# Feed-forward matmuls whose moving operand and PSUM bank are addressed backwards in odd units

## The edit

`tile` takes one more argument, `turn`. Where it is -1, the 512 columns and the extra columns of the moving operand, and the columns of the bank that they are written to, are both addressed with a step of -1. The same product lands in the same place of the bank. It is -1 in `in` units with odd `c` and in `down` units with odd `cb`, and 1 in the others. `first_unit` (`c` = 0) isn't touched.

```diff
-            def tile(s, half, parts, extra, at, spare=None):
+            def tile(s, half, parts, extra, at, spare, turn):
...
-                    m = nc.tensor.matmul(bank[3 * s + half], w, r[:, 0:LAT], start=i == 0, stop=i == n - 1)
+                    m = nc.tensor.matmul(bank[3 * s + half][:, ::turn], w, r[:, 0:LAT][:, ::turn], start=i == 0, stop=i == n - 1)
...
-                        m = nc.tensor.matmul(bank[3 * s + 2][:, 256 * half:256 * half + extra], w,
-                                             r[:, at:at + extra], start=i == 0, stop=i == n - 1)
+                        m = nc.tensor.matmul(bank[3 * s + 2][:, 256 * half:256 * half + extra][:, ::turn], w,
+                                             r[:, at:at + extra][:, ::turn], start=i == 0, stop=i == n - 1)
...
-                            tile(s, half, exact(w, h1, KC, P * half), extra, H1_CTX, (g_full, 1) if extra and c + half == 1 else None)
+                            tile(s, half, exact(w, h1, KC, P * half), extra, H1_CTX, (g_full, 1) if extra and c + half == 1 else None, -1 if c % 2 else 1)
...
-                            tile(s, j, exact(w, hid, hi - lo, P * j, (g_hid, FC * layer + lo) if cb + j == 0 else None), extra, HID_CTX)
+                            tile(s, j, exact(w, hid, hi - lo, P * j, (g_hid, FC * layer + lo) if cb + j == 0 else None), extra, HID_CTX,
+                                 None, -1 if cb % 2 else 1)
```

## The computation

```python
D_MODEL, SEQ, CTX_LEN, DEPTH = 1024, 512, 256, 2
D_FF = -(-8 * D_MODEL // (3 * 256)) * 256          # 2816

def swiglu(h, w_in, w_out):
    gate, up = jnp.split(h @ w_in, 2, axis=-1)
    return (jax.nn.silu(gate) * up) @ w_out

for i in range(DEPTH):
    ...
    x = x + g2 * swiglu(modulate(rms_norm(x, norm_gain[i, 1]), sh2, sc2), ffn_w_in[i], ffn_w_out[i])
    if need_ctx:                                    # layer 0 alone
        ...
        ctx = ctx + cg2 * swiglu(modulate(rms_norm(ctx, norm_gain[i, 1]), csh2, csc2), ffn_w_in[i], ffn_w_out[i])
```

## Where the time went without the edit

| | before |
|---|---|
| median of three runs | 2473.73 us |
| the profiled execution | 2474.97 us, its span 2472.9 us |
| TensorE matmul busy | 2402.8 us, 97% of the span |
| TensorE weight load busy | 2008.6 us, 81% |
| VectorE, ScalarE, GpSimd busy | 52%, 36%, 15% |
| mean granted TensorE clock | 0.994 of full speed |
| TensorE share of the chain that ended last | 59% |

### Its profile

How to read it: one execution, slowest core, us unless ns; L and a number is a source line. 1 busy time by engine, 2 the same in 40 slices (tenths; PEclk the granted TensorE clock), 3 DMA queues, 4 the chain that set the end, 5 groups by cost and what they waited for, 6 DMA issues and landing times.

```text
span 2472.9 us, 34710 instructions
## 1 busy us (share of the span) xinstructions
PE 2402.8 (97%) x14354; PEld 2008.6 (81%) x14354; DVE 1297.1 (52%) x2101; ACT 880.1 (36%) x1499; POOL 375.3 (15%) x301
## 2 busy tenths in 40 slices
PE   7999999999999999999999999999999999999999
PEld 6678888888887777656888887988989878877788
DVE  3775625543535776785333336366565445554433
ACT  4332111211224544434222224364545333444422
POOL 0210000000014444501000001143343410000000
PEclk9999999999999999999999999999999999999999
DMA  9734334334321111112333332221222121121222
GB/s 325 202 101 120 120 110 129 120 120 119 107 64 35 52 51 35 35 51 69 97 91 102 98 90 86 69 69 52 69 69 80 58 69 52 52 69 52 80 91 111
DMA packets 252744, 220.79 MB, mean 89 GB/s; under 512 B 7480, under 2 KB 243443, under 8 KB 252204
## 3 DMA queue, kind: packets, MB, share of 16 engines
q1 hardware_dynamic: 249072, 217.92, 29.0%
q10 hardware_dynamic: 3260, 0.58, 0.1%
q0 software_dynamic: 256, 0.07, 0.0%
HBM read 214.26 MB, written 6.29 MB: 89 GB/s over the span
## 4 chain that ended last, share of the span: by engine, by line
PE 59%; ACT 3%; DVE 3%; issue 2%; POOL 1%; DVEq 0%; ACTq 0%; POOLq 0%
PE two L688 10%; PE bank L1357 5%; PE bank L1548 4%; PE bank L688 4%; PE bank L1353 3%; PE bank L1334 3%; PE two L1288 3%; PE bank L1529 2%; PE bank L1054 2%; PE two L1159 2%; PE bank L1185 2%; PE two L1568 2%; PE bank L1024 1%; PE bank L1036 1%; PE two L1300 1%
## 5 line engine op out<-in xcount | busy, mean ns | idle before, releaser
L2573 DVE TENSOR_TENSOR wL<-ring,wH 128x512 fp32r<-128x512 f32 x224 | 181.9, 827 | 225.2 <-ACT wH L1843 225.0
L1834 ACT ACTIVATE wH<-ring 128x2048 fp32r<-128x2048 f32 (+1 forms) x80 | 149.2, 1864 | 270.9 <-PE bank L693 72.9
L2562 DVE TENSOR_TENSOR wL<-ring,wH 128x2048 fp32r<-128x2048 f32 (+1 forms) x80 | 178.9, 2236 | 81.2 <-ACT wH L1834 80.9
L688 PE MATMUL two<-h1H,wH 128*128 128x512 f32 x496 | 195.2, 394 | 0.0
L688 PE MATMUL two<-h1H,wL 128*128 128x512 f32 x496 | 193.4, 390 | 0.0
L688 PE MATMUL two<-h1L,wH 128*128 128x512 f32 x496 | 193.2, 390 | 0.0
L1843 ACT ACTIVATE wH<-ring 128x512 fp32r<-128x512 f32 x224 | 133.6, 623 | 58.5 <-PE bank L1334 21.0
L1913 ACT ACTIVATE gateS<-two 128x512 f32<-128x512 f32 x44 | 26.3, 598 | 330.0 <-PE bank L693 141.8
L2666 DVE SCALAR_TENSOR_TENSOR xT<-two,ada,xT 128x512 f32<-128x512 f32 (+1 forms) x48 | 30.6, 680 | 184.9 <-PE bank L693 65.7
L1357 PE MATMUL bank<-unH,wH 128*128 128x272 f32 (+1 forms) x368 | 112.0, 304 | 3.8 <-ACT cin L2104 2.1
L688 PEld LDWEIGHTS two<-h1H,wH 128*128 128x128 f32 x496 | 93.1, 188 | 20.5 <-issue 1.2
(11 more groups left out here) (646 smaller groups left out, 6963.2 us busy)
## 6 DMA issues: line engine op xcount, KB each, us to landing
ring<-in_ffn_w_in SPq DMA_DIRECT2D x88, 512.0 KB, 5.1
ring<-in_w_in SPq DMA_DIRECT2D x40, 1024.0 KB, 5.2
ring<-in_w_ada SPq DMA_DIRECT2D x32, 1024.0 KB, 5.2
ring<-in_ffn_w_out SPq DMA_DIRECT2D x16, 1024.0 KB, 5.2
early<-in_w_ada SPq DMA_DIRECT2D x12, 1024.0 KB, 12.0
ring<-in_diff_w_in SPq DMA_DIRECT2D x12, 1024.0 KB, 5.2
ring<-in_w_proj_ssd SPq DMA_DIRECT2D x8, 1024.0 KB, 5.0
ring<-in_ffn_w_out SPq DMA_DIRECT2D x8, 768.0 KB, 4.6
```

Source lines behind the costliest of these rows:

```text
L688: m = nc.tensor.matmul(bank[3 * s + half], w, r[:, 0:LAT], start=i == 0, stop=i == n - 1)
L1834: nc.scalar.activation(hi, raw, ACT.Copy).then_inc(w_hi, 1)
L2562: nc.vector.tensor_tensor(lo, raw, hi.bitcast(F32), ALU.subtract).then_inc(w_lo, 1)
L2573: nc.vector.tensor_tensor(lo, raw, hi.bitcast(F32), ALU.subtract).then_inc(q_lo, 1)
```

## Forecast, written ahead of the run

The prediction took gapless TensorE matmuls to bound the feed-forward stages; with backward columns costing the same, 0 us was added, giving 2474 us. The range was 2469 to 2905 us, its upper end set by a possible 342 + 86 = 428 us.

## On the chip

The edit hardly moved the run time (+0.45%).

| | before | after |
|---|---|---|
| median of six runs each | 2472.15 us (2470.07 to 2475.1) | 2483.4 us (2481.29 to 2485.68) |
| ratio, with its 95% interval | | 1.0045 (1.0032 to 1.0058) |
| the profiled execution, its span | 2474.97 us, 2472.9 us | 2481.29 us, 2479.2 us |
| first tile behind layer 0's `first_unit` to the chain's first long piece behind that stage (24 matmuls of the attention) | 172.80 to 801.94: 629.14 us | 173.44 to 806.52: 633.08 us |
| from there to layer 1's first tile behind `first_unit` | 801.94 to 1151.31: 349.37 us | 806.52 to 1155.91: 349.39 us |

The kernel became slower by 0.45%; the interval of the ratio doesn't reach 1. The two feed-forward stages grew by 3.94 and 5.59 us, and the stretch between them didn't change. The granted clock was 1.00 in both stages, before and after.

The account below looks back on a forecast made before the run.

Parts of the forecast that it names:

- the likeliest case: Whole kernel: time stays within 0.2% of before, at 2474 us; chance 0.5.
- what bounds the kernel: Feed-forward stages: TensorE sets the time, its 512-column matmuls running without a gap at full clock, one every 227 ns.
- nothing could be gained: Feed-forward stages: no instruction is removed and no reader of a bank can start earlier; chance of faster 0.04.
- if a backward column costs the same, the sum is 0 us: Turned feed-forward matmuls: a backward column costs 0.42 ns like a forward one, so 0 us is added, giving 2474 us.
- the slower case: Turned feed-forward matmuls: backward columns cost more than forward ones, up to 428 us in all; chance 0.46.
- VectorE's backward reads of PSUM: VectorE's additions: 255 columns take 473 ns backward, 483 ns forward, cited as support for an equal column price.
- A backward column takes two slots instead of one: Turned feed-forward matmuls: if TensorE combines neighbouring columns only when ascending, 428 us are added, giving 2902 us.
- one price per column for both widths: Turned feed-forward matmuls, slower side: 0.216 us more for each over 512 columns, 0.108 us over 256; 342 + 86 us.

## Review

### Why the prediction missed the likeliest case, and held with its range

**The main cause.** In these fp32r matmuls over 512 columns TensorE reads its moving operand more slowly when it walks down through memory: 24 matmuls over 512 columns take 5.60 us instead of 5.44, 6.7 ns more for each. With the read alone turned, the kernel took 1.0035 (1.0024 to 1.0047) times the time before; with the write alone turned, 1.0000 (0.9990 to 1.0009). When both went backwards only inside groups of 4 columns, with the groups ascending, it took 0.9996 (0.9987 to 1.0006). The traces agree: the feed-forward of the second layer, 348.18 us before and 353.77 us after, took 353.77 us with the read alone turned, 348.17 us with the write alone and 348.17 us with the groups of 4. So the price belongs to the descending order of the read over stretches longer than 4 columns, and not to the step of -1 between neighbours.

**The sum.** Layer 1 has 792 such matmuls: 792 x 6.7 ns = 5.3 us, where its tiles grew by 5.6 us in the trace; the other 0.3 us lie in the 16 forward halves that follow a backward one, 5.46 instead of 5.44 us each. Layer 0 has as many backward matmuls, but its stage grew by 3.9 us only. There the same 792 matmuls already took 181.96 us before, 229.7 ns each, and 186.05 us after, so 5.2 ns more each, 4.1 us; the rest of that stretch took a little less. Together the two stages grew by 9.5 us, or 0.38% of 2472 us; the six runs of each kernel gave 11 us, with an interval from 0.32 to 0.58%.

**Right: what bounds the kernel, and that nothing could be gained.** TensorE works through these tiles without a gap before and after, so each nanosecond per matmul lands in the total. Forward tiles kept their 5.44 us (5.46 us behind a backward one), and the 349.4 us between the two feed-forward stages stayed.

**Wrong: the step "if a backward column costs the same, the sum is 0 us", taken as the likeliest case.** It doesn't cost the same, and the 0.45% fell into the slower case, which had a chance of 0.46 against 0.5 for no change. The evidence for it was VectorE's backward reads of PSUM, 473 ns for 255 columns against 483 forwards. The prediction itself said that this bounds little, since VectorE spends 1.9 ns on a column and TensorE 0.42. It was also another memory: what turned out to be slow is a read of SBUF. In PSUM, going backwards is indeed free for TensorE's writes as well.

**Wrong: the size on the slower side.** "A backward column takes two slots instead of one" was priced at 428 us. Spread over 512 columns the measured 6.7 ns are 0.013 ns a column, a thirtieth of a slot of 0.42 ns. So the direction on that side was right, its mechanism was not: a read at half the rate turned up, but for another order. With every second column read first, then the others, 24 matmuls took 10.88 us instead of 5.44. The range, 2469 to 2905 us, held 2483.4 us only because it reached up to this price that never came due.

**Wrong: one price per column for both widths.** The sum charged 256-column matmuls half of what 512-column ones pay. They pay nothing that the trace shows: 24 of them take 2.87 us in either direction in layer 0. In a kernel whose second layer cut the matmuls to other widths, a backward one cost 6.5 ns more at 512 columns, 3.3 to 4.6 ns from 496 down to 384, 1.9 at 352, 0.0 at 320 and 1.7 at 288.

**The Trainium skill beside the measurements.** The Trainium skill, Advanced Engine Details and Errata, section SBUF Cachelines, says that SBUF has lines of 16 bytes and that at least two hits on a line are needed to hide the access. If two hits are also enough, a backward read, with four fp32 columns to a line, is free, and so is a read of every second column. Here the first costs 6.7 ns per 512 columns and the second doubles the time, so for these reads the measurements decide against that. The Trainium skill, on the same page, section PSUM Cachelines, says that two neighbouring elements should lie together for best throughput. The backward write keeps them together, and the trace agrees: 5.44 us for 24, as forwards.

**What stays open.** Why the price changes with the width as it does, with nothing at 320 columns and 1.7 ns at 288, why it is smaller in layer 0, and where in a matmul the 6.7 ns fall. Nor is the order settled in full: descending groups of 4 and of 16 columns cost the same 5.60 us as a plain backward read, and descending groups of 64 and of 256 nothing; a reading that fits these, and that no run tested by itself, is that many small descending jumps cost and few large ones don't. Groups of 16 read backwards with the groups ascending took 6.40 us, more than a read backwards throughout, which that reading doesn't explain.

### What to carry to other kernels

Where TensorE works without a gap, the order in which the moving operand is read has a price, and it has to be measured at the width in use: here 3% of each 512-column matmul for a read from the last column to the first (2% in layer 0, where wide and narrow matmuls take turns), nothing that the trace shows at 256 columns. If a product must be turned round, turn it on the write into PSUM, which was free. A turn inside groups of 2 or 4 columns was free on the read as well. An example from another engine and another memory says that an access is taken, not what it costs here.

### What the runs showed of the hardware that was not expected

- A step of 2 in the moving operand halves the rate (10.88 us for 24 matmuls over 512 columns instead of 5.44), and a step of 4 costs hardly more than a step of 2 (11.04 us).
- The price of a backward read doesn't fall evenly with the width: 0.0 ns per matmul at 320 columns, but 1.7 ns at 288 and 1.9 ns at 352.
- Backwards inside ascending groups of 16 columns costs 40 ns per matmul over 512 columns (6.40 us for 24), six times as much as backwards throughout, while groups of 2 and 4 are free.
- Forward spacing doesn't fall evenly with the width either: 24 matmuls take 0.08 us less for 16 columns fewer than 512 (5.36 instead of 5.44 us), and 0.16 us less for the next 16 (5.20 us).
